# Expert weights in 2 MiB pieces with 16 KB runs, and tokens gathered for two experts at a time

### What does this kernel compute?

```python
def swiglu_expert(xb, wg, bg, wu, bu, wd, bd):
    gate = jnp.minimum(xb @ wg + bg, SWIGLU_LIMIT)
    up = jnp.clip(xb @ wu + bu, -SWIGLU_LIMIT, SWIGLU_LIMIT)
    glu = gate * jax.nn.sigmoid(SWIGLU_ALPHA * gate)
    return ((up + 1.0) * glu) @ wd + bd

def routed_moe(h, wr, br, wg, bg, wu, bu, wd, bd):
    ...
    logits = (hf @ wr + br).astype(jnp.float32)
    top_v, top_i = lax.top_k(logits, TOP_K)          # 4 of 32
    gates = jax.nn.softmax(top_v, axis=-1)
    ...
    # out[token] += gate * swiglu_expert(hf[token], weights of the expert)
```

### What does the change do?

A transfer now carries 512 rows of a matrix (2 MiB), four consecutive rows to a partition, 16 KB in one run. The 12 slots are used as six pairs; the pairs begin at even slots, so for the first six transfers the waits are written out, after that a pair is free when the transfer six before it has been used. TensorE waits for and counts two pieces per matrix where it had four. The rows of activations, the router's weights and the activated product are interleaved by four where they were by two, which makes one VectorE instruction out of two in the activated product. Tokens are gathered for two experts at once (128 columns) in two halves of the model width, one half per expert step; the gathered tokens have two buffers of 1024 columns.

```diff
+PAIRS = RING // 2
+AT_END = AT_MOE + 6 * NE
...
-        Ptok = d_pool[:, 0:2 * CAP].rearrange("p (t s) -> p t s", t=2)
+        Ptok = d_pool[:, 0:256].rearrange("p (t s) -> p t s", t=2)
         Pgate = d_pool[:, 256:512].rearrange("p (t s) -> p t s", t=2)
         ysb = d_pool[:, 512:1024]
-        xe = at_pool.rearrange("p (b k s) -> p b k s", b=2, k=KT)
+        xe = [pool_.rearrange("p (k s) -> p k s", k=KT) for pool_ in (at_pool, moe_pool[:, 2048:3072])]
...
-            return AT_MOE + 12 * e + {GATE: 0 if e == 0 else -4, UP: 4, DOWN: 12 if e + 1 < NE else 8}[m]
+            return AT_MOE + 6 * e + {GATE: 0 if e == 0 else -2, UP: 2, DOWN: 6 if e + 1 < NE else 4}[m]
+        def pair_of(n):
+            return (n - AT_MOE + 3) % PAIRS
+        def pair_loaded(n):
+            return slot_loaded[2 * pair_of(n)]
+        def pair_loads(n):
+            before = len(range(2 * pair_of(n), AT_MOE, RING))
+            return 16 * (before + (n - AT_MOE) // PAIRS + 1)
+        def pair_rows(n):
+            return ring[:, 2 * pair_of(n):2 * pair_of(n) + 2, :].rearrange("p s w -> p (s w)")
...
-                return sp.dma_start(view.rearrange("p (k n) -> p k n", k=2),
-                                    w[0, bass.ds(e, 1), 256 * r:256 * (r + 1), :].rearrange("a (p k) n -> p (a k) n", p=P))
+                return sp.dma_start(view.rearrange("p (k n) -> p k n", k=4),
+                                    w[0, bass.ds(e, 1), 512 * r:512 * (r + 1), :].rearrange("a (p k) n -> p (a k) n", p=P))
 
             def load_matrix(m, e):
                 nonlocal n
                 assert n == at_moe(m, e)
-                for r in range(4):
-                    slot_free(n)
-                    load_rows(ring[:, n % RING, :], (w_gate, w_up, w_down)[m], e, r).then_inc(slot_loaded[n % RING], 16)
+                for r in range(2):
+                    if n < AT_MOE + PAIRS:
+                        sp.wait_ge(chunks_used, min(AT_MOE, 32 + 2 * (n - AT_MOE)))
+                    else:
+                        sp.wait_ge(chunks_used, n - PAIRS + 1)
+                    load_rows(pair_rows(n), (w_gate, w_up, w_down)[m], e, r).then_inc(pair_loaded(n), 16)
                     n += 1
...
-            def tokens_out(count, buf):
+            def tokens_out(count, buf, part):
 
                 act.wait_ge(ev("xe_ps"), count + 1)
-                nc.scalar.copy(xe[:, buf].rearrange("p k s -> p (k s)"), B[3]).then_inc(ev("xe_ready"), 1)
+                nc.scalar.copy(xe[buf][:, 4 * part:4 * part + 4, :].rearrange("p k s -> p (k s)"), B[3]).then_inc(ev("xe_ready"), 1)
...
-            tokens_out(0, 0)
-            tokens_out(1, 1)
+            tokens_out(0, 0, 0)
+            tokens_out(1, 0, 1)
+            tokens_out(2, 1, 0)
...
-                if e + 2 < NE:
-                    tokens_out(e + 2, e % 2)
-                rows_out(e, at_moe(DOWN, e) + 4)
+                if e + 3 < NE:
+                    tokens_out(e + 3, (e + 3) // 2 % 2, (e + 3) % 2)
+                rows_out(e, at_moe(DOWN, e) + 2)
...
-            def pick_tokens(e):
+            def pick_tokens(pair):
 
                 for t in range(2):
-                    ins = V.tensor_scalar(Ptok[:, t, :], slot_no[:, 0:CAP], rank[:, t, e:e + 1], None, ALU.is_equal)
+                    for u in range(2):
+                        ins = V.tensor_scalar(Ptok[:, t, CAP * u:CAP * (u + 1)], slot_no[:, 0:CAP],
+                                              rank[:, t, 2 * pair + u:2 * pair + u + 1], None, ALU.is_equal)
...
-                for r in range(2):
-                    cols = slice(256 * r, 256 * (r + 1))
-                    ins = V.scalar_tensor_tensor(ab[:, cols].rearrange("p (k m) -> p m k", k=2), upb[:, cols].rearrange("p (m k) -> p m k", k=2), 1.0,
-                                                 actb[:, cols].rearrange("p (m k) -> p m k", k=2), ALU.add, ALU.mult)
-                ins.then_inc(ev("a_ready"), 1)
...
-            def gather(count):
-
-                pe.wait_ge(ev("tok_ready"), count + 1)
-                for k in range(KT):
+            def gather(pair, part):
+                pe.wait_ge(ev("tok_ready"), pair + 1)
+                gather_part(part)
+            def gather_part(part):
+                for k in range(4):
                     for t in range(2):
-                        ins = mm(B[3][:, CAP * k:CAP * (k + 1)], rows[:, t, P * k:P * (k + 1)], Ptok[:, t, :],
+                        ins = mm(B[3][:, P * k:P * (k + 1)], rows[:, t, P * (4 * part + k):P * (4 * part + k + 1)], Ptok[:, t, :],
                                  start=t == 0, stop=t == 1)
                 ins.then_inc(ev("xe_ps"), 1)
 
             def main_rows(m, e, r):
 
                 n = at_moe(m, e) + r
-                slot_wait(n)
-                return ring[:, n % RING, :]
+                pe.wait_ge(pair_loaded(n), pair_loads(n))
+                return pair_rows(n)
 
             def over_rows(m, e, r):
-                return ring[:, 4 * m + r, :]
+                return pair_rows(AT_MOE + 2 * m + r)
 
             def product(bank, m, e, lhsT, arrived, pick=None):
 
...
                     row = ident[:, NE * (m + 1) + e:NE * (m + 1) + e + 1].to_broadcast([P, CAP]) if pick is None else pick
                     for half in range(2):
                         mm(bank[CAP * half:CAP * (half + 1), :], row, mbias[:, 512 * half:512 * (half + 1)], start=True, stop=False)
-                for r in range(4):
-                    w = arrived(m, e, r).rearrange("p (k n) -> p k n", k=2)
-                    for kk in range(2):
+                for r in range(2):
+                    w = arrived(m, e, r).rearrange("p (k n) -> p k n", k=4)
+                    for kk in range(4):
                         for half in range(2):
-                            ins = mm(bank[CAP * half:CAP * (half + 1), :], lhsT(2 * r + kk), w[:, kk, 512 * half:512 * (half + 1)],
-                                     start=m == 2 and r == 0 and kk == 0, stop=r == 3 and kk == 1)
+                            ins = mm(bank[CAP * half:CAP * (half + 1), :], lhsT(4 * r + kk), w[:, kk, 512 * half:512 * (half + 1)],
+                                     start=m == 2 and r == 0 and kk == 0, stop=r == 1 and kk == 3)
                     ins.then_inc(chunks_used, 1)
 
             def combine(count):
...
                 ins.then_inc(ev("combined"), 1)
 
             def tokens(e):
-                return lambda k: xe[:, e % 2, k, :]
+                return lambda k: xe[e // 2 % 2][:, k, CAP * (e % 2):CAP * (e % 2 + 1)]
 
             def a_tile(k):
 
...
                            start=True, stop=False)
 
             keep_clock(2, B[2])
-            gather(0)
+            gather(0, 0)
 
             pe.wait_ge(ev("onehot_ready"), 1)
             mm(B[0][:, 128:144], cst[:, C_OFF:C_OFF + 1].to_broadcast([P, P]), onehot, start=True, stop=True)
...
             mm(B[0][:, 160:161], ones[:, 0:1].to_broadcast([P, P]), flag, start=True, stop=True).then_inc(ev("list_ps"), 1)
             pe.wait_ge(ev("mbias_loaded"), 48)
             pe.wait_ge(ev("xe_ready"), 1)
+            gather(0, 1)
             pe.wait_ge(ev("over_list"), 1)
+            pe.wait_ge(ev("xe_ready"), 2)
             product(B[0], GATE, 0, tokens(0), main_rows)
-            gather(1)
+            gather(1, 0)
             for e in range(NE):
                 product(B[1], UP, e, tokens(e), main_rows)
                 if e:
                     combine(e - 1)
                 if e + 1 < NE:
-                    pe.wait_ge(ev("xe_ready"), e + 2)
                     pe.wait_ge(ev("gate_min"), e + 1)
                     product(B[0], GATE, e + 1, tokens(e + 1), main_rows)
                 act_transpose(e)
-                if e + 2 < NE:
-                    gather(e + 2)
+                if e == 0:
+                    pe.wait_ge(ev("xe_ready"), 3)
+                if e + 3 < NE:
+                    gather((e + 3) // 2, (e + 3) % 2)
                 pe.wait_ge(ev("aT_ready"), e + 1)
                 product(B[2], DOWN, e, a_tile, main_rows)
-                if e + 2 < NE:
-                    pe.wait_ge(ev("xe_ready"), e + 3)
+                if e + 3 < NE:
+                    pe.wait_ge(ev("xe_ready"), e + 4)
...
```

More of the change, by code:

```diff
@@ L59 @@
 AT_MOE = AT_MODG2 + 4
-AT_END = AT_MOE + 12 * NE
+PAIRS = RING // 2
+AT_END = AT_MOE + 6 * NE
 WOUT = [2, 3, 0, 1]
@@ L375, in _ @@
                         e = sp.value_load(small_i[0:1, bass.ds(j, 1)], min_val=0, max_val=NE - 1)
-                        sp.wait_ge(chunks_used, j * 12 + AT_END)
-                        for cidx in range(12):
-                            load_rows(ring[:, cidx, :], (w_gate, w_up, w_down)[cidx // 4], e, cidx % 4).then_inc(ev("over_loaded"), 16)
+                        sp.wait_ge(chunks_used, j * 6 + AT_END)
+                        for cidx in range(6):
+                            load_rows(pair_rows(AT_MOE + cidx), (w_gate, w_up, w_down)[cidx // 2], e, cidx % 2).then_inc(ev("over_loaded"), 16)
```

(53 more changed lines are left out.)

### What did one profiled run look like?

The page is one execution under the profiler, slowest core; times in us unless marked ns, Lnnn a source line. Parts: engine busy times, 40 slices in busy tenths (PEclk is TensorE's granted clock), DMA queues, the critical chain, the costliest instruction groups (busy, mean ns, idle before and its releaser), DMA issues.

```text
span 1227.2 us, 13618 instructions
## 1 busy us (share of the span) xinstructions
PE 1178.6 (96%) x5974; PEld 546.0 (44%) x5974; DVE 256.9 (21%) x567; ACT 142.9 (12%) x273; POOL 20.2 (2%) x39
## 2 busy tenths in 40 slices
PE   6599999999999999999999999999999999999995
PEld 1288975464444444444444444444443333333321
DVE  1325574421111111111111111111111111111113
ACT  1122423111000000000000100000000000000001
POOL 3100000000000000000000000000000000000000
PEclk9599999999999999999999999999999999999998
DMA  9993439639999999999999999999999999999993
GB/s 319 331 362 120 153 122 394 250 127 398 383 422 421 421 421 421 421 422 421 420 421 421 422 420 421 421 421 421 421 421 421 422 420 421 420 422 422 419 422 113
DMA packets 86051, 456.00 MB, mean 372 GB/s; under 512 B 7968, under 2 KB 21300, under 8 KB 36711
## 3 DMA queue, kind: packets, MB, share of 16 engines
q1 hardware_dynamic: 82928, 446.73, 90.1%
q0 software_dynamic: 2064, 6.98, 1.7%
q10 hardware_dynamic: 998, 1.40, 0.5%
HBM read 453.38 MB, written 1.70 MB: 371 GB/s over the span
## 4 chain that ended last, share of the span: by engine, by line
PE 60%; DMA 22%; DVE 2%; SPq 1%; issue 0%; ACT 0%; DVEq 0%
PE bank L1471 39%; DMA ring<-in_w_up 22%; PE bank L1447 7%; PE bank L1466 4%; PE bank L1482 4%; PE bank L1347 2%; PE bank L1495 1%; PE bank L1142 1%; PE bank L1502 1%; SPq L352 1%; PE bank L1174 0%; PE bank L1149 0%; PE bank L1415 0%; PE bank L1511 0%; PE bank L1383 0%
## 5 line engine op out<-in xcount | busy, mean ns | idle before, releaser
L1471 PE MATMUL bank<-ring,at_pool 128*64 128x512 f32 x2048 | 456.7, 595 | 5.6 <-DMA ring<-in_w_up 4.5
L1471 PEld LDWEIGHTS bank<-ring,at_pool 128*64 128x64 f32 x2048 | 145.7, 137 | 306.1 <-issue 270.3
L1471 PE MATMUL bank<-ring,k_pool 128*64 128x512 f32 x1024 | 227.5, 596 | 2.6 <-ACT k_pool L626 1.4
L1471 PEld LDWEIGHTS bank<-ring,k_pool 128*64 128x64 f32 x1024 | 70.3, 137 | 134.1 <-issue 125.0
L1447 PE MATMUL bank<-d_pool,rows 128*128 128x64 f32 x1024 | 118.0, 273 | 0.0
L1447 PEld LDWEIGHTS bank<-d_pool,rows 128*128 128x128 f32 x1024 | 116.9, 192 | 1.3 <-issue 1.3
L626 ACT COPY k_pool<-bank 128x512 f32<-128x512 f32 x32 | 18.7, 585 | 579.0 <-PE bank L1495 579.0
L1019 DVE COPY cumT<-bank 128x256 f32<-128x256 f32 x32 | 13.6, 424 | 346.2 <-PE bank L1502 346.2
L1025 DVE TENSOR_SCALAR k_pool<-bank 128x512 f32<-128x512 f32 x32 | 22.1, 691 | 256.5 <-PE bank L1471 256.5
L1466 PE MATMUL bank<-kv_pool,cst 128*64 128x512 f32 x256 | 69.4, 620 | 0.7 <-DVE small_i L1054 0.7
L1482 PE MATMUL bank<-d_pool,cumT 64*128 64x512 f32 x256 | 63.6, 615 | 0.6 <-DVE cumT L1019 0.6
(11 more groups left out here) (295 smaller groups left out, 544.4 us busy)
## 6 DMA issues: line engine op xcount, KB each, us to landing
ring<-in_w_gate SPq DMA_DIRECT2D x128, 1024.0 KB, 20.5
ring<-in_w_up SPq DMA_DIRECT2D x128, 1024.0 KB, 21.4
ring<-in_w_down SPq DMA_DIRECT2D x128, 1024.0 KB, 20.7
ring<-in_w_mod SPq DMA_DIRECT2D x24, 1024.0 KB, 9.4
ring<-in_w_in SPq DMA_DIRECT2D x13, 1024.0 KB, 12.5
ring<-in_w_out SPq DMA_DIRECT2D x4, 1024.0 KB, 6.9
k_pool<-in_const_masks POOLq DMA_DIRECT2D x1, 1024.0 KB, 7.9
g<-in_b_mod POOLq DMA_DIRECT2D x2, 512.0 KB, 12.2
```

The lines of the kernel that those rows point to most:

```text
L1471: ins = mm(bank[CAP * half:CAP * (half + 1), :], lhsT(2 * r + kk), w[:, kk, 512 * half:512 * (half + 1)], start=m == 2 and r == 0 and kk = ...
```

### How long did it take before?

| | before |
|---|---|
| time, median of 3 (lowest to highest) | 1229.23 us (1227.69 to 1230.12) |
| the profiled execution: its own time, and its span | 1229.05 us, 1227.2 us |
| granted TensorE clock, mean of the span | 0.98 |
| PE busy | 1178.6 us (96%) |
| DVE busy | 256.9 us (21%) |
| ACT busy | 142.9 us (12%) |
| SyncE's DMA queue: moved, share of 16 engines | 446.73 MB, 90.1% |
| chain that ended last: PE, DMA | 60%, 22% |

### What was expected?

Weight transfers were taken to bound the kernel from about 900 us. Terms: 14 us from the rate, less 3 at the start and 2 at the end, plus 1 for stalls: about 10 to 11 us less, 1218.5 us, range 1211 to 1231.

### What happened to the run time?

The edit saved 1.4% of the run time.

The changed kernel took 1212.12 us (median of 4, 1209.76 to 1213.26), the kernel before 1228.46 us beside it: a ratio of 0.9864, 95% interval 0.9844 to 0.9883, or 16.3 us less. The forecast was 1218.5 us, about 10 us less.

What follows compares the result with a forecast made beforehand.

Steps and rivals of the forecast that it cites:

- the transfers bound the end: From about 900 us to the last expert, weight transfers were taken as the limit, with a period of 30.05 us per expert.
- TensorE's lead was being spent: Until about 900 us TensorE, at 29.16 us an expert, only uses up its lead over the full ring; transfers run at 421 GB/s throughout.
- the rate rises by a fixed cost per packet: Expert weight transfers: about 9 ns fixed per packet, so 16 KB runs give 427.5 GB/s instead of 421, 14 us less.
- the halved gathers give nothing at the end: Per expert, saving half of 3.68 us of gathers only brings the crossing to transfer-bound earlier, with no gain at the end.
- 1 us of early stalls: Early in the expert stage, faster TensorE means fewer stalls, which may return 1 us.
- The charge for larger pieces: Cost set against the rate gain: about 3 us at the first refill and 2 us after the last piece lands.
- 3 us at the start: At the first expert, refill waits for 2 MiB used and two gathers with a copy between: about 3 us later.
- 2 us at the end: After the last 2 MiB piece lands, its products run 3.9 us where 1.94 did: 2 us more.

### Why was the prediction right in direction and rate, and too small in size?

**The cause of the gain.** The expert weights are 384 MiB, of which 372 (390.1 MB) are transferred while the experts run, and in that stage the transfers set the end. Runs of 16 KB instead of 8 KB let them go at 427.8 GB/s instead of 420.9. Shown by taking it away: with transfers of 2 MiB and paired gathers kept, but 8 KB runs, the kernel took 1224.6 us and the rate was 421.3 GB/s; with 16 KB runs it took 1212.1. Each was timed beside the kernel before, at 0.9971 and 0.9864 of it, and that is 13.1 us. The second, smaller cause is that the paired gathers shorten the phase in which the full ring throttles the transfers: with the gathers alone the kernel gained 0.44% on the kernel before, 5.4 us (interval 3.6 to 7.2), and 4 to 5 us when executions with the same mean granted clock (0.984) are compared.

**That the transfers bound the end, and TensorE's lead was being spent: right.** Before, the chain of waits changed from matmuls at 29.16 us an expert to transfers at about 900 us; after, at 475 us, and PE busy fell from 1178.6 to 1128.5 us without being the end of anything.

**That the rate rises by a fixed cost per packet: right.** The prediction drew a line through 1 KB packets at 349 GB/s and 8 KB packets at 421, and read 427.5 GB/s at 16 KB, 14 us less; measured were 427.75, and 390.1 MB at 427.75 are 15 us less than at 420.9. Runs of 4 KB in the same 2 MiB transfers moved 409.25 GB/s, and 4, 8 and 16 KB lie on one line of 9.2 to 9.4 ns a packet. The number of transfers is not the lever: halved with the runs left at 8 KB, it moved the rate from 420.9 to 421.3.

The line of the three run sizes, continued to no packets at all, leaves 4.903 - 9 x 0.0093 = 4.819 us for 2 MiB, 435.2 GB/s. This is an estimate, with a small packet counted like a large one; by it, longer runs than 16 KB could bring at most 1.7% more.

The Trainium skill, "DMA: Bandwidth & Descriptors", section "Why small descriptors are slow (HBM only)", says that a DMA engine has a fixed overhead of about 3 cycles for each packet on its internal bus. At the 850 MHz that the Trainium skill gives for the fabric in the section "Where 436 GB/s comes from" of the same title, this would be an estimated 3.5 ns. The traces agree that each packet has a cost, but not on its size: it was 9.2 to 9.4 ns here, which decides, and where in the transfer it arises they do not show. The latter section of the Trainium skill puts the ceiling of the SBUF ports at 435.2 GB/s. The estimate above comes out at the same figure. The section also says that for transfers between HBM and SBUF the core's share of HBM, about 358 GB/s, is the limit. This kernel, running on one core, held 427.75 GB/s, and the measurement decides.

**That the halved gathers give nothing at the end, beyond 1 us of early stalls: wrong.** This is the step that failed. It took the transfers to run at 421 GB/s all along, from rows of the middle of the kernel, and so judged the gathers only where transfers are the limit. But when the first expert starts, the ring is full and the queue nearly idle (26 GB/s from 260 to 270 us in the kernel before), and a transfer can start only when a piece has been used. As long as the ring is full, the transfers run at TensorE's pace and every microsecond of TensorE's is one of the transfers', which can't be made up later since they set the end. Before, 38.05 MB were moved in the 100 us from the first expert product on, with paired gathers alone 40.08 MB; the difference is 4.8 us at 421 GB/s, of 6.7 in the whole expert stretch. Of the 6.7 us, 1.4 are TensorE's granted clock, at 0.50 during much of the first expert product in the execution of before; some 5 are left for the gathers, where 1 was forecast.

The new transfers with the old gathers took 1220.0 us, 7.5 us (0.61% by the ratios to the kernel before) more than the whole change, and matmuls led the chain until 1163 us, since TensorE's 29.16 us an expert are hardly less than the transfers' 29.4. The 1215 us expected of it, with 3 us for the gathers, were too few. But in its profiled execution TensorE lost 2.3 us to two falls of the granted clock to 0.50 at the start of the stretch, and the one timed execution with a mean clock of 0.983 took 1215.5 us, the three with 0.978 and 0.979 took 1219.3 to 1221.5. Less the clock's part an estimated 5 us are left here too, so it is not shown that the gathers are worth more with the faster transfers.

**The charge for larger pieces: 3 us at the start was somewhat too much, 2 us at the end right.** The first refill was issued 0.85 us later, not 3, but the execution of before had its first product at half the granted clock (8.43 us instead of 7.07), which hid part of the charge. At full clock the first refill came 3.67 us after the start of the first product with 2 MiB pieces and 1.94 us with 1 MiB pieces and the new gathers, so a larger piece costs 1.7 us there. The second gather and the copy cost little: from the first gather to the first expert product it was 6.39 us, with the one gather of before 6.25. Together that is about 2 us. The products of the last up piece ran 3.65 us after its landing, where 3.9 were forecast, and at the end it was 31.0 us from the last up piece instead of 29.3. With the new gathers and runs of 8 KB, 2 MiB instead of 1 MiB made the kernel 2 to 3 us slower (1224.6 us against 1221.5, with overlapping intervals).

The sum by the traces: 15.0 us by the rate, if it held for all 390.1 MB; 3.3 us for the rest of the expert stretch (933.4 - 915.1 = 18.3, less the 15.0), which are the fewer early stalls, net of the later refill, and the 1.4 us of clock; 1.7 back at the end; 0.5 for the later start of the first product. That makes 16.1 us, the difference of the two spans. The forecast had 14 by the rate, 1 by fewer stalls, and took off 3 at the start and 2 at the end.

### What carries over to other kernels?

Where a stage is bound by transfers, look first at how long each contiguous run per partition is and only then at the size of the transfer: the packets can be counted in the profile, and two run sizes in one trace give the line on which a third can be read. When such a stage starts with full buffers, the consumer sets the pace until they have drained, so its work counts in full there, even where it is far from the limit afterwards; read the bytes moved in the first stretch, not the rate in the middle. A larger piece has to be paid for at both ends.

### What did the runs show of the hardware?

- A packet cost 9.2 to 9.4 ns of a DMA engine's time beyond its bytes, from 4 to 16 KB: no size up to 16 KB ended the gain.
- Packets of 1 KB gave 349 GB/s, 4 KB 409, 8 KB 421, 16 KB 428, all from HBM to SBUF on one core.
- Gathers with 64 moving columns took 3.68 us for 32 matmul records and with 128 columns 1.95 us for 16: 0.115 and 0.122 us a record. Twice the columns at nearly the same cost per instruction.
- TensorE's granted clock was at 0.50 for about 3 us at the first expert product in the two profiled executions with the old gathers, after one gather, three products with a single or 16 columns and 0.7 us without work, and at 1.00 there in the four with the new ones. Some 40 us later it fell to 0.50 again for 3 us in two executions, that of the new transfers with the old gathers (308 to 311 us) and that with 4 KB runs (297 to 300 us). What makes it fall was not tested by itself.
- The timed executions of the kernel before with a mean granted clock of 0.983 or 0.984 took 1225.3 to 1226.1 us, those with 0.979 or 0.980 took 1227.2 to 1230.2: a difference of a few us between kernels has to be read with the clock beside it.
